# Context loaded behind the modulation weights, its square sums placed between the products of the second pool tile

## The chip, the cores and the metric

One Trainium2 chip (trn2), one core. A time is the device time of one execution in microseconds (us). Before the change, the median of 3 runs is 3177.02 us (3176.73 to 3177.19).

## The reference

Two networks run one after the other on 512 tokens of width 1024, all in 32-bit floats: a block with gated linear attention, pooling and a mixture of 16 experts, then two layers of attention and feed-forward. Only the start of the first block is touched by the change. What is computed there:

```python
sh1, sc1, gt1, sh2, sc2, gt2 = jnp.split((jax.nn.silu(c) @ ada_w[i] + ada_b[i])[:, None, :], 6, axis=-1)
csh1, csc1, cgt1, csh2, csc2, cgt2 = jnp.split(jax.nn.silu(c_ctx) @ ada_w[i] + ada_b[i], 6, axis=-1)
h_f, h_b = context_states(ctx, norm1_g[i], csh1, csc1, w_in[i], w_decay_up[i], b_decay[i])
x, _, _ = mixer_sublayer(x, norm1_g[i], sh1, sc1, gt1, h_f, h_b, pool_latent, *mix_w)

def rms_norm(x, g):
    xf = x.astype(jnp.float32)
    y = xf * lax.rsqrt(jnp.mean(xf * xf, axis=-1, keepdims=True) + EPS)
    return (y * g.astype(jnp.float32)).astype(x.dtype)

def modulate(x, g, shift, scale):
    return rms_norm(x, g) * (1 + scale) + shift
```

Both the tokens x (512 of them) and the context ctx (256) are normed by their root mean square and then scaled and shifted by vectors from the modulation product. Of the normed tokens, four groups of 128 channels ("pool" tiles) are box-summed over a grid with windows 2, 4, 8 and 16 (`pool_latent`). Keys, values and decay rates are made of tokens and context alike.

## The kernel before, in words

Activations lie transposed: features on the 128 partitions, tokens along the free axis, so that a width of 1024 is KD = 8 tiles. All weights come as one stream of slots of 512 KB (8 tiles of 128x128) which SyncE (SP) loads in a fixed order into a ring of 12 places (`block.sync`). A place is loaded again once TensorE (PE) has told over the semaphore `slot_read` that it has read it; the telling rides on the next product that is neither the last of its tile nor a square sum (`mm`, `free=False`).

The order on every engine is written out by hand, one program for each of `block.tensor`, `block.scalar` (ACT), `block.vector` (DVE) and `block.gpsimd` (POOL). The start of the program, with the names used below:

- **ACT** starts the loads of the small parameters, of x and of the constants, makes the squares of x (`sq`, two buffers), and PE sums them over the partitions with a product with ones (`first_sums(0, T)`, into bank 3). After the fifth square ACT starts the load of the context (`hc`, 1 MB). Logarithm and exponential turn the sums into `rstd`, the reciprocal root. Then ACT does the same for the context (256 wide, sums in bank 4). Behind that, and behind a wait for the turned modulation (`adaT`), it starts two loads for POOL: `inv_d` (the reciprocals of the window counts, 1 MB) and `cs1_d` (masks, 0.5 MB).
- **PE** multiplies the modulation weights (`ada_step`, 16 slots, with two of eight steps ahead of the square sums of x and six behind), then does `first_sums(1, CTX)`, the 8 square sums of the context, then turns the modulation (`adaT`, 4 transposes), and then makes the four pool tiles, `gemm(n1("pool", g), ...)`, 8 products of 128x512 each, with a step of the later modulation behind each (`late_step`, two slots). The keys follow (`gemm2`, each a product of 512 and one of 256 columns per weight tile) as tiles k0 to k3.
- **DVE** multiplies x by its `rstd`, copies the modulation out of its bank, makes scale and shift from the turned one, applies them to `h` (tokens) and `hc` (context), and copies each pool tile out for POOL (`pu[g]`). There are two such buffers, so the copies of pool tiles 2 and 3 first wait until POOL has finished tile 0 and tile 1 (`pooled`). The copies of the key tiles stand behind them in DVE's program.
- **POOL** waits for both loads (`loaded_scan`), and then box-sums the four tiles one after the other.

Products rotate through three banks in the order in which tiles are numbered: ada, adaT, pool 0 to 3, k0 to k3 and so on. A tile can begin once the tile three numbers before it has been copied out (`begin`, `taken1`):

```python
            def begin(n):

                if N[0].base + n >= BANKS:
                    N[0].wait_taken(pe, n - BANKS)
                return N[0].bank(n)
```

So k0 needs the copy of pool 1, k1 that of pool 2, and k2 that of pool 3.

Of the kernel before, what the change touches and what calls it, by code (L numbers as in the profile page):

```python
# [17 lines left out]
ALU = mybir.AluOpType  # L18
# [4 lines left out]
T, D, CTX, MEM = 512, 1024, 256, 256  # L23
KD, TT = D // P, T // P
# [223 lines left out]
def two_blocks(nc, stream, xT_d, ctxT_d, memT_d, pos_d, cst_d, cs1_d, cse_d, inv_d, pr1_d, pr2_d, out_d):  # L248
    ctx = ExitStack()
    with ctx:  # L250
# [13 lines left out]
        sq = sb("sq", [P, 2, T])  # L264
        rstd = sb("rstd", [P, 2, T])
# [3 lines left out]
        bank = ctx.enter_context(nc.psum_tensor("bank", [P, 8, 512], F32))  # L269
# [14 lines left out]
        mods = carve(96, "p (n c) -> p n c", c=2)  # L284
        amp = carve(24, "p (s n) -> p s n", s=3)
# [3 lines left out]
        hc = carve(2048, "p (k t) -> p k t", k=KD)  # L289
# [158 lines left out]
        def c_(name):  # L448
            o, w = CST[name]
            return cst[:, o:o + w]  # L450
# [16 lines left out]
        loaded_x, loaded_cst = sem("loaded_x"), sem("loaded_cst")  # L467
# [4 lines left out]
        made1, taken1 = sem("made1"), sem("taken1")  # L472
# [7 lines left out]
        rstd_made = sem("rstd_made")  # L480
        h_made = sem("h_made")
# [41 lines left out]
        x_squared, x_summed = sem("x_squared"), sem("x_summed")  # L523
# [173 lines left out]
        def _(pe):  # L697
# [35 lines left out]
            W = Weights()  # L733
            N = [None]

            def mm(out, lhsT, rhs, start, stop, loose=False, free=True):
                ins = pe.matmul(out, lhsT, rhs, start=start, stop=stop, skip_group_check=loose)  # L737
                if W.owed and free and not stop:
                    ins.then_inc(slot_read, W.owed)
                    W.owed = 0  # L740
                return ins
# [7 lines left out]
            def gemm(n, rhs, nk, width=T, m=P, normed=None):  # L749

                b = begin(n)
                for k in range(nk):
                    if normed is not None:
                        pe.wait_ge(normed[0], normed[1] + k + 1)
                    ins = mm(b[0:m, 0:width], W.tile(), rhs(k), k == 0, k == nk - 1)
                ins.then_inc(N[0].made_sem, 1)
                W.done()
# [303 lines left out]
            n1 = N[0].no  # L1061
# [6 lines left out]
                return ins  # L1068
            ada_bank = begin(n1("ada"))

            def first_sums(i, width):

                for k in range(KD):
                    pe.wait_ge(x_squared, KD * i + k + 1)
                    mm(bank[:, 3 + i, 0:width], c_("ones"), sq[:, k % 2, 0:width], k == 0, k == KD - 1, free=False
                       ).then_inc(x_summed, 1)
            for k in range(KD):
                ins = ada_step(ada_bank, k)
                if k < KD - 1:
                    W.done()  # L1080
                if k == 1:
                    pe.wait_ge(loaded_cst, 16)
                    first_sums(0, T)
            ins.then_inc(made1, 1)
            W.done()
            first_sums(1, CTX)
            N[0].wait_taken(pe, n1("ada"))
            b = begin(n1("adaT"))
            for q in range(4):
                ins = pe.transpose(b[:, P * q:P * q + P], adar[:, P * q:P * q + P], c_("ident"))  # L1090
            ins.then_inc(made1, 1)
            xh = lambda k: h[:, k, :]
# [8 lines left out]
                    W.done()  # L1101

            for g in range(4):
                gemm(n1("pool", g), xh, KD, normed=(h_made, 0) if g == 0 else None)
                late_step(f"pool{g}")
            pe.wait_ge(h_made, 2 * KD)

# [14 lines left out]
            for i, (src, w) in enumerate(((xh, T), (ch, CTX))):  # L1122
                b = begin(n1("r", i))
                for k in range(KD):
                    ins = mm(b[32 * (k % 4):32 * (k % 4) + 32, 0:w], rates[k][:, 0:32], src(k), k < 4, k >= 4, loose=True)
# [30 lines left out]
            for m in range(6):  # L1156
                b = begin(n1("v", m))
                for k in range(KD):
                    lhs = hc[:, k, P * m:P * m + P] if m < 2 else h[:, k, P * (m - 2):P * (m - 1)]
                    ins = mm(b, lhs, quads[k], k == 0, k == KD - 1)  # L1160
# [3 lines left out]
            for g in range(4):  # L1164
                b = begin(n1("poolw", g))
# [4 lines left out]
            for d in range(1, 4):  # L1170
# [3 lines left out]
                if d == 3:  # L1174
                    pe.wait_ge(late_copied, 2)
                    for i in range(2):
                        for q in range(4):
                            ins = pe.transpose(bank[:, i, P * q:P * q + P], adar_late[:, i, P * q:P * q + P], c_("ident"))
# [11 lines left out]
            for i in range(11):  # L1190
                for dr in range(2):
                    b = begin(kv_no(i, dr))
                    c = i if dr == 0 else (3 - i if i < 4 else 15 - i)
                    r = slice(64 * (c % 2), 64 * (c % 2) + 64)
                    for hh in range(4):
                        half = slice(64 * (hh % 2), 64 * (hh % 2) + 64)
                        ins = mm(b[half, P * (hh // 2):P * (hh // 2) + P],
                                 kdT[c // 8][r, c // 2 % 4, 2 * dr + hh // 2, half],
                                 vall[r, c // 2, P * hh:P * hh + P], True, True, loose=True)
# [70 lines left out]
            for j in range(4):  # L1270
                for k in range(KD):
                    if j == 0 and k == 4:
                        ms_sum("rms_2")
                    ins = mm(bank[:, j, 0:MEM], W.tile(), mem0[:, k, :], k == 0, k == KD - 1)
# [4 lines left out]
            for k in range(KD):  # L1279
                group = slice(32 * (k % 4), 32 * (k % 4) + 32)  # L1280
                ins = mm(bank[group, MS_BANK, :], pr1[:, wro + 32 * k:wro + 32 * k + 32], h[:, k, :], k < 4, k >= 4, loose=True)
            ins.then_inc(parts_made, 1)
            b = begin(n1("logits"))
            pe.wait_ge(parts_copied, 1)
            for m in range(TT):
                ins = mm(b[:, E * m:E * m + E], tmp[:, P * m:P * m + P], p1("stack"), True, True)
            ins.then_inc(made1, 1)
            b = begin(n1("affT"))
            pe.wait_ge(routed, 2)
            for m in range(TT):  # L1290
                ins = pe.transpose(b[0:E, P * m:P * m + P], aff[:, 2, m, :], c_("ident"))
            ins.then_inc(made1, 1)
            for m in range(TT):
                for half in range(2):
                    i = 2 * m + half
# [4 lines left out]
                    for k in range(4):  # L1300
                        ins = pe.transpose(bank[:, 2 + i % 3, P * k:P * k + P], h[:, 4 * half + k, P * m:P * m + P], c_("ident"))  # L1301
                    ins.then_inc(h2k_made, 1)
            quads = [W.tile(4) for _ in range(KD)]
            for m in range(2):
                pe.wait_ge(kv_taken, m + 1)
                for k in range(KD):
                    ins = mm(bank[:, m, :], mem0[:, k, P * m:P * m + P], quads[k], k == 0, k == KD - 1)
                ins.then_inc(kv_made, 1)
            W.done()
            b = begin(n1("slotT"))  # L1310
            pe.wait_ge(routed, 3)
            for m in range(TT):
                ins = pe.transpose(b[:, E * m:E * m + E], slot[:, P * m:P * m + P], c_("ident")[0:E, 0:E])
# [73 lines left out]
            for pair in range(E // 2):  # L1387
# [16 lines left out]
                for half in range(2):  # L1404
                    pe.wait_ge(a_ready, pair * 2 + (half + 1))
                    for k in range(4):
                        ins = pe.transpose(bank[:, 4 + half, P * k:P * k + P],  # L1407
                                           acts[:, P * (4 * half + k):P * (4 * half + k) + P], c_("ident"))
# [16 lines left out]
            for l in range(LAYERS):  # L1425
# [97 lines left out]
                b = bank[:, 0, :]  # L1523
                pe.wait_ge(blocks_made, l + 1)
                for m in range(16):
                    w = W.tile()
                    for i, r in enumerate((slice(0, 64), slice(64, P))):
                        ins = mm(b[r, 0:2 * NCMP], w[:, r], cmpb[i][:, m, :, :], m == 0, m == 15, loose=True)
# [4 lines left out]
                for g, r in enumerate((slice(0, 64), slice(64, P))):  # L1533
                    ins = mm(bank[r, 1, 0:CB], p2("w2k")[0:64, 0:64], cmp_hid[0:64, g, :], True, True, loose=True)
                ins.then_inc(cmp_made, 1)
                for g in range(2):
                    ins = mm(bank[:, 2, 64 * g:64 * g + 64], cmp_hid4[64:P, g, :, :].rearrange("p t c -> p (t c)"),
                             p2("w2v")[64:P, 64:P], True, True, loose=True)
# [31 lines left out]
                b = begin(no("lat"))  # L1570
                for k in range(KD):
                    if k == 4:
                        ms_sum(("q", l))
                    ins = mm(b, W.tile(), xh(k), k == 0, k == KD - 1)
                ins.then_inc(made2, 1)
                W.done()
                for k in range(KD):
                    group = slice(32 * (k % 4), 32 * (k % 4) + 32)
                    ins = mm(bank[group, 0, :], W.tile()[:, 0:32], xh(k), k < 4, k >= 4, loose=True)
# [13 lines left out]
                b = begin(no("kr", 0))  # L1593
# [69 lines left out]
        def _(act):  # L1663
# [23 lines left out]
            N = Numbers(ONE, made1, taken1, 0, 0, ONE_FIXED)  # L1687
            n1 = N.no
# [8 lines left out]
            act.wait_ge(loaded_cst, 16)  # L1697
            for i, (src, width) in enumerate(((x, T), (hc, CTX))):
                if i:
                    act.wait_ge(loaded_x, 32)  # L1700
                for k in range(KD):
                    if KD * i + k >= 2:
                        act.wait_ge(x_summed, KD * i + k - 1)
                    act.activation(sq[:, k % 2, 0:width], src[:, k, :], ACT.Square).then_inc(x_squared, 1)
                    if i == 0 and k == 4:
                        act.dma_start(hc, ctxT_d).then_inc(loaded_x, 16)
                act.wait_ge(x_summed, KD * i + KD)
                act.activation(rstd[:, i, 0:width], bank[:, 3 + i, 0:width], ACT.Ln, bias=c_("eps"), scale=1.0 / D)
                act.drain()
                act.activation(rstd[:, i, 0:width], rstd[:, i, 0:width], ACT.Exp, scale=-0.5).then_inc(rstd_made, 1)  # L1710
            N.wait_made(act, n1("adaT"))
            act.dma_start(yflat[:, 0:2048], inv_d).then_inc(loaded_scan, 16)
            act.dma_start(cs1, cs1_d).then_inc(loaded_scan, 16)

# [85 lines left out]
            for m in range(TT):  # L1800
                for half in range(2):
                    i = 2 * m + half
# [393 lines left out]
        def _(dve):  # L2196
            dr = dve.drain
            N = Numbers(ONE, made1, taken1, 0, 0, ONE_FIXED)
            n1 = N.no
# [50 lines left out]
            for k in range(KD):  # L2250
                dve.tensor_scalar(h[:, k, :], h[:, k, :], amp[:, 0, k:k + 1], mods[:, k, 0:1], ALU.mult, ALU.add
                                  ).then_inc(h_made, 1)
            dve.wait_ge(rstd_made, 2)
            for k in range(KD):
                dve.tensor_tensor(hc[:, k, :], hc[:, k, :], rstd[:, 1, 0:CTX], ALU.mult)
            dr()
            for k in range(KD):
                dve.tensor_scalar(hc[:, k, :], hc[:, k, :], amp[:, 1, k:k + 1], mods[:, k, 1:2], ALU.mult, ALU.add
                                  ).then_inc(h_made, 1)
            dve.wait_ge(zeroed, 2)  # L2260
            for g in range(4):
                N.wait_made(dve, n1("pool", g))
                if g >= 2:
                    dve.wait_ge(pooled, g - 1)
                dve.tensor_copy(pu[g].rearrange("p (r c) -> p r c", r=ROWS)[:, :, 8:72],
                                N.bank(n1("pool", g)).rearrange("p (r c) -> p r c", r=ROWS)).then_inc(taken1, 1)
                dr().then_inc(pool_in, 1)
# [1172 lines left out]
```

## Time and profile before

| | |
|---|---|
| median of 3 runs | 3177.02 us |
| the profiled execution | 3176.86 us |
| its span, first to last instruction | 3175.1 us |
| PE busy | 3096.2 us (98%) |
| DVE busy | 1470.9 us (46%) |
| ACT busy | 685.4 us (22%) |
| POOL busy | 354.1 us (11%) |
| start of the first pool product on PE | 41.62 us |

The span is the time between first and last instruction in the trace; the execution's own time is 1.76 us longer. Positions such as "at 41.62" are microseconds from the span's start. Each 32-bit product shows as two records on PE. The granted clock is given as a share of 2.4 GHz: 1.00 is the upper level, 0.50 the lower (1.2 GHz), and a value between is a mixture over the stretch.

### The profile page before, as it was taken

Reading aid. Unit: us, or ns where it says so; the run is one execution under the profiler, and the core shown is the slowest. Engines: PE = TensorE matmul, PEld = TensorE weight load, DVE = VectorE, ACT = ScalarE, POOL = GpSimd, SP = SyncE. Lnnn points to the kernel's source line nnn. Section 1 sums busy time; section 2 is a strip of 40 time slices with the busy share of each in tenths; the row PEclk is TensorE's granted clock in tenths of the full one; section 3 lists DMA queues with packets and bytes.
Section 4 is the critical chain, followed back from the end, with each engine's and each line's share of the span. In section 5 each row is a group of like instructions: output and inputs, shape, how many; then the busy total and the mean of one; then the engine's idle time right before and its main releaser. Section 6 shows DMA issues by size and latency. Waiting matters only on the chain.

```text
span 3175.1 us, 39259 instructions
## 1 busy us (share of the span) xinstructions
PE 3096.2 (98%) x15590; PEld 2122.0 (67%) x15590; DVE 1470.9 (46%) x2853; ACT 685.4 (22%) x1409; POOL 354.1 (11%) x307
## 2 busy tenths in 40 slices
PE   8999999999999999999999999999989999999998
PEld 2445785444433586766866888857768487588887
DVE  2254663211113656636624554445575565355443
ACT  2041221000002417324021000033371321300000
POOL 4400010000000353110000000001231101100000
PEclk9999999999999999999999999999999999999999
DMA  8241247999997121121222222222202112122221
GB/s 336 102 166 41 80 176 285 409 409 408 410 409 287 54 87 54 47 87 40 87 73 73 80 93 87 101 73 74 93 9 93 60 60 100 54 80 93 80 93 40
DMA packets 120150, 435.27 MB, mean 137 GB/s; under 512 B 13344, under 2 KB 15136, under 8 KB 119200
## 3 DMA queue, kind: packets, MB, share of 16 engines
q1 hardware_dynamic: 114768, 417.91, 35.0%
q10 hardware_dynamic: 5200, 14.84, 1.2%
q8 instruction: 125, 2.05, 0.3%
q14 instruction: 57, 0.47, 0.0%
HBM read 428.50 MB, written 4.19 MB: 136 GB/s over the span
## 4 chain that ended last, share of the span: by engine, by line
PE 91%; DVE 4%; ACT 2%; DMA 1%; issue 1%; DVEq 1%; SPq 0%; ACTq 0%
PE bank L737 90%; DMA ring<-in_stream 1%; PE bank L1462 1%; ACT arena L1893 1%; DVE arena L2871 1%; DVEq L2867 0%; ACT arena L1903 0%; ACT arena L1944 0%; PE bank L1457 0%; DVE arena L2869 0%; DVE arena L2899 0%; PE bank L1407 0%; DVE arena L2453 0%; PE bank L1301 0%; DVE arena L2410 0%
## 5 line engine op out<-in xcount | busy, mean ns | idle before, releaser
L737 PE MATMUL bank<-arena 128*128 128x256 f32 (+11 forms) x5632 | 947.8, 368 | 36.0 <-ACT arena L1893 17.2
L737 PEld LDWEIGHTS bank<-arena 128*128 128x128 f32 (+4 forms) x5632 | 653.0, 172 | 282.0 <-issue 145.0
L737 PE MATMUL bank<-arena,ring 128*128 128x256 f32 (+2 forms) x1952 | 514.5, 418 | 3.1 <-DVE y L2332 1.8
L737 PE MATMUL bank<-h,ring 128*128 128x256 f32 (+2 forms) x1776 | 512.1, 445 | 1.6 <-issue 1.3
L737 PEld LDWEIGHTS bank<-arena,ring 128*128 128x128 f32 (+1 forms) x1952 | 345.5, 185 | 152.1 <-issue 107.9
L737 PEld LDWEIGHTS bank<-h,ring 128*128 128x128 f32 (+1 forms) x1776 | 325.6, 187 | 149.3 <-issue 113.0
L2177 POOL TENSOR_TENSOR sq<-sq 128x512 f32<-128x512 f32 (+1 forms) x67 | 88.4, 1319 | 1767.8 <-ACT sq L1676 1767.8
L737 PE MATMUL bank<-ring,arena 128*64 128x512 f32 (+2 forms) x1120 | 258.3, 602 | 14.9 <-ACT arena L1695 12.3
L737 PE MATMUL bank<-y,arena 128*128 128x256 f32 (+1 forms) x1100 | 247.1, 381 | 0.0
L737 PEld LDWEIGHTS bank<-y,arena 128*128 128x128 f32 x1100 | 208.5, 190 | 31.1 <-issue 3.0
L737 PE MATMUL bank<-y,ring 128*128 128x256 f32 (+1 forms) x752 | 216.6, 442 | 0.0
L737 PEld LDWEIGHTS bank<-ring,arena 128*64 128x64 f32 (+2 forms) x1120 | 81.2, 137 | 174.3 <-issue 151.6
L737 PEld LDWEIGHTS bank<-y,ring 128*128 128x128 f32 x752 | 142.8, 190 | 67.3 <-issue 53.3
L1893 ACT ACTIVATE arena<-bank,arena 128x256 f32<-128x256 f32 (+5 forms) x288 | 142.1, 504 | 128.0 <-DVE arena L2869 75.1
L1676 ACT ACTIVATE sq<-x 128x512 f32<-128x512 f32 x64 | 40.1, 630 | 423.4 <-DVEq L3161 256.8
L737 PE MATMUL bank<-h,arena 128*128 128x256 f32 (+2 forms) x460 | 107.3, 452 | 0.0
L1903 ACT ACTIVATE arena<-bank 128x1024 f32<-128x1024 f32 (+3 forms) x120 | 92.8, 773 | 57.1 <-PE bank L1462 52.3
L2746 DVE TENSOR_TENSOR arena<-arena,bank 128x512 f32<-128x512 f32 x16 | 11.0, 690 | 199.9 <-PE bank L737 199.9
L3171 DVE TENSOR_TENSOR x<-x,bank 128x256 f32<-128x256 f32 x48 | 20.2, 422 | 160.0 <-PE bank L737 159.4
L737 PEld LDWEIGHTS bank<-h,arena 128*128 128x128 f32 (+2 forms) x460 | 67.7, 171 | 28.0 <-issue 19.5
L737 PE MATMUL bank<-ring,h 128*128 128x408 f32 (+1 forms) x192 | 78.2, 548 | 0.0
L737 PE MATMUL bank<-arena,h 128*128 128x256 f32 x352 | 77.5, 378 | 0.0
(341 smaller groups left out, 2834.9 us busy)
## 6 DMA issues: line engine op xcount, KB each, us to landing
ring<-in_stream SPq DMA_DIRECT2D x618, 512.0 KB, 4.8
arena<-in_stream SPq DMA_DIRECT2D x108, 512.0 KB, 13.4
h<-in_stream SPq DMA_DIRECT2D x36, 512.0 KB, 12.0
sig<-in_stream SPq DMA_DIRECT2D x17, 512.0 KB, 12.6
sq<-in_stream SPq DMA_DIRECT2D x17, 512.0 KB, 13.0
x<-in_xT ACTq DMA_DIRECT2D x1, 2048.0 KB, 11.8
arena<-memory_kv ACTq DMA_DIRECT2D x4, 512.0 KB, 6.9
outT<-h ACTq DMA_DIRECT2D x8, 256.0 KB, 2.1
```

What stands on the lines that cost most here:

```text
L737: ins = pe.matmul(out, lhsT, rhs, start=start, stop=stop, skip_group_check=loose)
L1462: ins = pe.transpose(bank[:, 4 + i, at:at + 64], probs[r, n % 3, side, P * b:P * b + P], c_("ident")[r, r])
L1676: act.activation(sq[:, min(k, 1), 0:width], src(k), ACT.Square).then_inc(squared, 1)
L1893: ins = act.activation(probs[:, n % 3, side, c], bank[:, 2 * (n % 2) + side, c], ACT.Exp, bias=nbias[:, n % 4, i:i + 1], accum_out=den[:, ...
L1903: act.activation(probsT[:, n % 2, :, 0:P * u["nb"]], bank[:, 4:6, 0:P * u["nb"]], ACT.Copy).then_inc(turned_out, 1)
L2177: pool.tensor_tensor(sq[:, 0, 0:width], sq[:, 0, 0:width], sq[:, 1, 0:width], ALU.add).then_inc(added, 1)
L2746: dve.tensor_tensor(acts[:, 512 * half:512 * half + 512], sg[:, half, :], bank[:, 2 + half, :], ALU.mult).then_inc(a_ready, 1)
L2871: ins = dve.tensor_reduce(nbias[:, n % 4, 0:4].rearrange("p (g j) -> p g j", g=2), S[:, :, 0:2 * nk].rearrange("p g (j c) -> p g j c", j=2 ...
L3171: dve.tensor_tensor(xq[:, part, :], xq[:, part, :], bank[:, b, 0:H2], ALU.add).then_inc(down_taken, 1)
```

## The change

ACT starts the load of the context later: no longer between the squares of x, but behind the wait for the finished modulation product (`ada`). PE no longer makes the 8 square sums of the context ahead of the transposes; each now follows one of the 8 products of pool tile 1. DVE norms and modulates the context between its copies of pool tile 1 and pool tile 2. ACT's wait for `adaT` ahead of POOL's two loads is gone; the loads stay behind the context's root in ACT's program.

```diff
-            def first_sums(i, width):
-
-                for k in range(KD):
-                    pe.wait_ge(x_squared, KD * i + k + 1)
-                    mm(bank[:, 3 + i, 0:width], c_("ones"), sq[:, k % 2, 0:width], k == 0, k == KD - 1, free=False
-                       ).then_inc(x_summed, 1)
+            def first_sum(i, k, width):
+
+                pe.wait_ge(x_squared, KD * i + k + 1)
+                mm(bank[:, 3 + i, 0:width], c_("ones"), sq[:, k % 2, 0:width], k == 0, k == KD - 1, free=False
+                   ).then_inc(x_summed, 1)
...
             ins.then_inc(made1, 1)
             W.done()
-            first_sums(1, CTX)
             N[0].wait_taken(pe, n1("ada"))
...
             for g in range(4):
-                gemm(n1("pool", g), xh, KD, normed=(h_made, 0) if g == 0 else None)
+                if g == 1:
+                    b = begin(n1("pool", g))
+                    for k in range(KD):
+                        ins = mm(b, W.tile(), xh(k), k == 0, k == KD - 1)
+                        if k == KD - 1:
+                            ins.then_inc(made1, 1)
+                        first_sum(1, k, CTX)
+                    W.done()
+                else:
+                    gemm(n1("pool", g), xh, KD, normed=(h_made, 0) if g == 0 else None)
                 late_step(f"pool{g}")
...
                 if i:
+                    N.wait_made(act, n1("ada"))
+                    act.dma_start(hc, ctxT_d).then_inc(loaded_x, 16)
                     act.wait_ge(loaded_x, 32)
...
-                    if i == 0 and k == 4:
-                        act.dma_start(hc, ctxT_d).then_inc(loaded_x, 16)
...
-            N.wait_made(act, n1("adaT"))
             act.dma_start(yflat[:, 0:2048], inv_d).then_inc(loaded_scan, 16)
             act.dma_start(cs1, cs1_d).then_inc(loaded_scan, 16)
...
-            dve.wait_ge(rstd_made, 2)
-            for k in range(KD):
-                dve.tensor_tensor(hc[:, k, :], hc[:, k, :], rstd[:, 1, 0:CTX], ALU.mult)
-            dr()
-            for k in range(KD):
-                dve.tensor_scalar(hc[:, k, :], hc[:, k, :], amp[:, 1, k:k + 1], mods[:, k, 1:2], ALU.mult, ALU.add
-                                  ).then_inc(h_made, 1)
             dve.wait_ge(zeroed, 2)
             for g in range(4):
+                if g == 2:
+                    dve.wait_ge(rstd_made, 2)
+                    for k in range(KD):
+                        dve.tensor_tensor(hc[:, k, :], hc[:, k, :], rstd[:, 1, 0:CTX], ALU.mult)
+                    dr()
+                    for k in range(KD):
+                        dve.tensor_scalar(hc[:, k, :], hc[:, k, :], amp[:, 1, k:k + 1], mods[:, k, 1:2], ALU.mult, ALU.add
+                                          ).then_inc(h_made, 1)
                 N.wait_made(dve, n1("pool", g))
```

The order of the instructions on PE, from the modulation products (ring, arena) to the third pool tile. "h,ring 128x512" is a product of a pool tile, "sq,cst 128x256" a square sum of the context, "cst,arena" a transpose. Before:

```order
L737 MATMUL bank<-ring,arena 32x512 x24
L737 MATMUL bank<-sq,cst 128x256 x8
L1090 MATMUL bank<-cst,arena 128x128 x4
L737 MATMUL bank<-h,ring 128x512 x8
L737 MATMUL bank<-ring,arena 32x512 x4
```

And with the change:

```order
L737 MATMUL bank<-ring,arena 32x512 x24
L1089 MATMUL bank<-cst,arena 128x128 x4
L737 MATMUL bank<-h,ring 128x512 x8
L737 MATMUL bank<-ring,arena 32x512 x4
L737 MATMUL bank<-h,ring 128x512
L737 MATMUL bank<-sq,cst 128x256
L737 MATMUL bank<-h,ring 128x512
L737 MATMUL bank<-sq,cst 128x256
L737 MATMUL bank<-h,ring 128x512
```

The transposes follow the modulation products directly, and products of pool tile 1 alternate with square sums (eight pairs, of which two and a half are shown).

The order on ACT, from the root of x's sums to POOL's two loads. Before:

```order
L1710 ACTIVATE rstd<-rstd 128x512
L1704 ACTIVATE sq<-arena 128x256 x8
L1708 ACT_TABLE_LOAD
L1708 ACTIVATE rstd<-bank,cst 128x256
L1710 ACT_TABLE_LOAD
L1710 ACTIVATE rstd<-rstd 128x256
L1712 DMA y<-in_inv 128x2048
L1713 DMA arena<-in_cs 128x1024
```

And with the change:

```order
L1718 ACTIVATE rstd<-rstd 128x512
L1709 DMA arena<-in_ctxT 128x2048
L1714 ACTIVATE sq<-arena 128x256 x8
L1716 ACT_TABLE_LOAD
L1716 ACTIVATE rstd<-bank,cst 128x256
L1718 ACT_TABLE_LOAD
L1718 ACTIVATE rstd<-rstd 128x256
L1719 DMA y<-in_inv 128x2048
L1720 DMA arena<-in_cs 128x1024
```

The context's load has moved to the place between the two roots; the loads of `inv` and `cs` stand behind the context's root in both.

## Rows read from the trace of the kernel before

**Rows 1.** The page: busy time and share of the span of each engine.

```profile
PE 3096.2 (98%) x15590; PEld 2122.0 (67%) x15590; DVE 1470.9 (46%) x2853; ACT 685.4 (22%) x1409; POOL 354.1 (11%) x307
```

**Rows 2.** Chain that ended last, 0 to 130: start, us, what.

```profile
27.16 6.95 DMA ring<-in_stream
```

**Rows 3.** Timeline of PE: start, us, engine, line, operation, tiles, shape [idle before].

```profile
35.14 4.75 PE L737 MATMUL bank<-sq,cst 128*128 128x256 f32 x16
39.72 0.60 PE L1090 MATMUL bank<-cst,arena 128*128 128x128 f32 x4
41.62 7.10 PE L737 MATMUL bank<-h,ring 128*128 128x512 f32 x16 [1.30 <-issue]
48.66 1.07 PE L737 MATMUL bank<-ring,arena 128*32 128x512 f32 x8
...
80.80 3.63 PE L737 MATMUL bank<-arena,ring 128*128 128x256 f32 x16
...
85.36 7.13 PE L737 MATMUL bank<-h,ring 128*128 128x512 f32 x16
...
159.04 3.60 PE L737 MATMUL bank<-y,arena 128*128 128x512 f32 x8
```

**Rows 4.** Timeline of DVE, 28 to 77.

```profile
28.62 4.91 DVE L2230 TENSOR_TENSOR h<-x,rstd 128x512 f32<-128x512 f32 x8 [21.08 <-ACT rstd L1710]
35.25 0.69 DVE L2203 COPY arena<-bank 128x512 f32<-128x512 f32 x1 [1.73 <-PE bank L737]
40.36 0.19 DVE L2234 TENSOR_TENSOR arena<-bank,arena 128x32 f32<-128x32 f32 x1 [4.41 <-PE bank L1090]
...
44.63 2.77 DVE L2255 TENSOR_TENSOR arena<-arena,rstd 128x256 f32<-128x256 f32 x8
47.48 2.68 DVE L2258 TENSOR_SCALAR arena<-arena 128x256 f32<-128x256 f32 x8
...
76.28 0.69 DVE L2265 COPY arena<-bank 128x512 f32<-128x512 f32 x1 [10.71 <-POOL y L2087]
```

**Rows 5.** Timeline of ACT and its DMA queue, 40 to 42.

```profile
40.44 0.47 ACT L1708 ACTIVATE rstd<-bank,cst 128x256 f32<-128x256 f32 x1
...
41.40 0.46 ACTq L1713 DMA_DIRECT2D arena<-in_cs  x1
```

**Rows 6.** Timeline of POOL: first operations of tiles 0 and 2, last of tile 3.

```profile
50.95 1.24 POOL L2061 TENSOR_TENSOR arena<-arena 128x632 f32<-128x632 f32 x1 [44.76 <-DMA arena<-in_cs]
...
76.14 3.92 POOL L2061 TENSOR_TENSOR arena<-arena 128x632 f32<-128x632 f32 x3
...
118.79 1.10 POOL L2087 TENSOR_TENSOR y<-y,arena 128x512 f32<-128x512 f32 x1
```

**Rows 7.** DMA issues, 0 to 130: tiles, queue, count, KB each, median us to landing.

```profile
ring<-in_stream SPq DMA_DIRECT2D x55, 512.0 KB, 6.4
...
arena<-in_ctxT ACTq DMA_DIRECT2D x1, 1024.0 KB, 7.9
y<-in_inv ACTq DMA_DIRECT2D x1, 1024.0 KB, 6.6
...
arena<-in_cs ACTq DMA_DIRECT2D x1, 512.0 KB, 9.4
```

**Rows 8.** Stretches: length, busy PE, PEld, DVE, ACT, POOL, granted clock, DMA share, GB/s.

```profile
50.00:55.00 5.00, 5.00 (x13) 2.18 (x12) 0.75 (x2) 0.00 (x0) 3.66 (x4) 1.00 1.03 411
55.00:60.00 5.00, 5.00 (x19) 1.73 (x18) 0.69 (x1) 0.00 (x0) 4.71 (x3) 1.00 0.41 156
```

**Rows 9.** The same view for two stretches with a lower clock.

```profile
475.00:485.00 10.00, 8.29 (x40) 7.34 (x41) 7.46 (x19) 4.83 (x9) 0.00 (x0) 0.66 0.01 2
2306.00:2314.00 8.00, 5.46 (x52) 3.50 (x54) 3.94 (x8) 6.92 (x16) 5.55 (x5) 0.79 0.20 67
```

**Rows 10.** Timeline of PE in and before those two stretches.

```profile
473.82 1.04 PE L737 MATMUL bank<-arena,tmp 128*128 128x16 f32 x8 [0.90 <-DVE tmp L2651]
476.71 1.01 PE L1291 MATMUL bank<-cst,arena 128*16 128x128 f32 x4 [1.86 <-DVE arena L2665]
...
2308.54 1.93 PE L737 MATMUL bank<-arena 64*128 64x512 f32 x4 [2.83 <-ACT arena L1893]
```

More of the change, by code:

```diff
@@ L1082, in _ @@
                     pe.wait_ge(loaded_cst, 16)
-                    first_sums(0, T)
+                    for i in range(KD):
+                        first_sum(0, i, T)
             ins.then_inc(made1, 1)
             W.done()
-            first_sums(1, CTX)
             N[0].wait_taken(pe, n1("ada"))
```

## The prediction

> **What bounds the kernel now.** I read the page first. TensorE is busy for 98% of the span [rows 1], so whatever shifts its program shifts the end, and an engine beside it matters only where TensorE waits for it. Then the chain of waits for the first 130 us. Up to 34.11 it is the stream of weights: the load of the last modulation slot, issued at 27.16, takes 6.95 us [rows 2]. From 41.62 it is TensorE alone. Between the two lie, on TensorE's timeline, the 8 square sums of the context (35.14 to 39.72, 4.6 us, since each waits for ACT's square), the transposes (0.60) and 1.30 us of waiting for the modulated tokens [rows 3]. After that I read the three engines beside it, for what each has to spare. POOL begins when its loads have landed, at 50.95, and needs until 76.14 for the first two tiles [rows 6]; DVE's copy of pool tile 3 waited for that and ran from 76.28 to 76.97 [rows 4]; and TensorE needs this copy for tile k2, which it began at 85.36 [rows 3]. POOL's path thus has 8.3 us to spare. It is the number on which the forecast turns.
>
> **Context behind the modulation weights.** The context is 1.05 MB, and the DMA engines were saturated (share 1.03, 411 GB/s as late as 50 to 55) [rows 8]. Taken out from ahead of the last modulation slots, it frees 1.05 MB / 411 GB/s = 2.6 us: the last slot lands at 31.5 instead of 34.1, and the products of it, which ended 1.03 us behind the landing, at 32.6. The bounds are 0 (the slot is issued at 27.16 and waits for something else) and 2.6; I take 2.6, since the engines were full.
>
> DVE then is late next: its 8 products of x and the root end at 28.62 + 4.91 = 33.5 [rows 4], and the copy of the modulation stands behind them. Copy 0.69, transposes 0.60 and the 1.30 us to the first pool product [rows 3, 4], with some 0.1 of handing over, give 36.2 for the first pool product instead of 41.62: **5.4 us sooner**. The order shows nothing else between.
>
> **The square sums inside pool tile 1.** Eight products of 256 columns take 80.80's 3.63 us for eight [rows 3], all of it weights and columns that TensorE must now pass in a dense stretch: **3.6 us later** from there on. Pool tile 0 takes 7.04 and its late step 0.99 [rows 3], so tile 1 begins at 44.2 and, at 7.04 + 3.6, ends at 54.9. ACT keeps up: the context is issued at 32.6, lands by the old 7.9 us [rows 7] at 40.5, and from then on a square (0.43) is due only every 1.33 us. The slack before TensorE would wait for it is 3 us. By TensorE alone the change is worth 5.4 - 3.6 = 1.8 us, and k2 could begin at 83.6.
>
> **DVE's context work** (2.77 + 2.68 us) [rows 4] moves behind the root, to about 57.4 to 62.9. Keys need it only after pool tile 3, at 72: no cost. The copy of pool tile 2 behind it waits for POOL anyway, as before.
>
> **POOL's two loads.** They stand behind the context's root on ACT's queue. Removing the wait for the turned modulation gives nothing, as the root comes last. Before, the logarithm began at 40.44 and the second load was issued at 41.40, 0.96 later [rows 5]. Now the last sum ends at 54.9, so the logarithm begins at 55.1 and the second load is issued at 56.05. How long it takes no row shows for this moment. It took 9.4 us in full queues [rows 7]; 1.57 MB for both loads at 411 GB/s are 3.8, which is the floor. Before, the engines were busy for another 0.41 x 5 = 2 us after 55 [rows 8], with these 3.8 us of loads still among their work; now they are nearly idle by 55, but three ring slots are asked for just behind. I take 6.2, near the 6.6 of the first load and the 6.4 median of a ring slot [rows 7], and keep 3.8 and 9.4. POOL begins at 62.4 instead of 50.95, finishes tile 1 after the same 25.2 us at 87.6, DVE's copy ends at 88.4 and **k2 begins at 88.45**. TensorE was ready at 83.6: the stall is 4.85 us, and against 85.36 of before the program is **3.1 us late**. All that the earlier start won is inside this stall, so the result no longer depends on it except through the moment of the last sum.
>
> Behind k2 nothing gives the 3.1 us back: POOL ended at 119.9 and would at 131.4, and its tiles are needed at 159 [rows 3, 6]; the rest follows TensorE.
>
> **TensorE's clock.** The rows show what a silence does here. After 2.83 us of waiting, up to 2308.54, the granted clock over 2306 to 2314 was 0.79: 0.21 x 8 / 0.5 = 3.4 us at the lower level of 1.2 GHz [rows 9, 10]. After waits of 0.90 and 1.86 us round 1.04 us of products, it was 0.66 over 475 to 485: 6.8 us at the lower level [rows 9, 10]. Half of such a stretch is lost where it lies under dense products: 1.7 or at most 3.4 us, nothing if it falls wholly into the silence. A stall of 4.85 us is longer than either silence, so I put **1.7 us** on it, the value of the nearest row (one silence, then dense work). The Trainium skill ("TensorE: Matmul & The Clock Gate", Part 1) says the same as a rule: the throttled state is the default and only activity releases it. By it the sum has this term; without it the sum ends at +3.1. The trace agrees, with 0.79 and 0.66.
>
> **The sum**: -5.4 + 3.6 + 4.85 + 1.7 = +4.8 us. The profiled execution took 3176.86 us, which gives 3181.7; that execution lies 0.16 below the median of the runs (3177.02), so this is +0.15%. A measurement of this kernel can tell about 0.2% from no change, 6.35 us: the forecast is no change that can be told, and slightly slower in the records.
>
> **Rivals.**
> - *The clock does not fall in the stall* (the lower stretch ends before k2 begins): +3.1, 3180.0. For it: where the fall begins within a silence varies in the rows. Against: two shorter silences cost clock.
> - *The clock falls at the start too.* Between 32.6 and 36.2 TensorE has only the transposes: silences of 1.7 and 1.3 us, much like the 0.90 and 1.86 ahead of 476.71 [rows 10]. Then pool tile 0 loses 1.7 to 3.4 us, the last sum and POOL's loads move with it one for one, and the result is 3183.4 to 3185.1. Against: these silences are the shorter sum.
> - *POOL's loads are slow, and the kernel is measurably slower.* The place is the landing of the masks. If they take the old 9.4 us, POOL begins 3.2 us later: +8.0, 3184.9. It decides from 7.8 us of load on. For it: three ring slots are issued at the same time. Against: the backlog of before is gone.
> - *The modulation products end no sooner* (the change does not do what its first half says): the first pool product is at 37.9, everything is 1.7 later, 3183.4. Against: the saturated engines.
> - *POOL's lateness is covered*: TensorE never waits and the 1.8 us are won, 3175.1. It would need POOL to begin by 57.5, 1.5 us after the issue, less than the floor of 3.8. Even with the sums free the gain could not pass 5.4 us, so a gain over 0.2% has almost no case.
>
> **How the numbers follow.** Forecast 0.41; no clock loss 0.15; clock loss at both places 0.20; slow loads 0.12; no sooner landing 0.08; covered 0.04. The range runs from the second case with loads 2 us quicker (3178.2) to the two upper cases (3185.0). Slower by over 0.2% (past 3183.4) takes most of the third and fourth case and half of the fifth, with some mixtures: 0.28. Faster by over 0.2%: 0.01. The rest, 0.71, is within 0.2%.
>
> **What would show it.** Right: the first pool product near 36.2; square sums between the products of tile 1 without waits; POOL's first operation near 62.4, released by the load of the masks; TensorE idle for some 5 us ahead of the product of k2 near 88.4, released by DVE's copy; a granted clock below 1.00 just behind it. Wrong: POOL beginning before 58, or no idle time ahead of k2 (then the path I follow is not the one that decides); an idle stretch inside pool tile 1 (the context came too late); or time lost at a place past 130 us, where I foresee none.

## The result and the profile after

| | before | with the change |
|---|---|---|
| median | 3177.59 us (8 runs, 3175.5 to 3179.5) | 3185.53 us (8 runs, 3184.0 to 3187.5) |
| ratio, 95% interval | | 1.0026 [1.0016, 1.0036] |
| the profiled execution, its span | 3176.86, 3175.1 us | 3187.50, 3185.7 us |

The change makes the kernel 7.9 us slower, a little past the 0.2% that a measurement tells. The forecast was 3181.7 us with a range from 3178.2 to 3185.0, so the time lies 0.5 us above the range. The profiled execution is the slowest of its eight, and is 10.6 us behind that of before; of these, 8.2 us are reached by 100.5 us, and the rest is told below.

The timeline of TensorE (start, us, engine, line, operation, tiles, shape, idle before), from the end of the modulation to k3:

```profile
32.45 1.05 PE L737 MATMUL bank<-ring,arena 128*32 128x512 f32 x4 [0.30 <-DMA ring<-in_stream]
35.09 0.66 PE L1089 MATMUL bank<-cst,arena 128*128 128x128 f32 x4 [1.58 <-DVE arena L2210]
37.05 8.80 PE L737 MATMUL bank<-h,ring 128*128 128x512 f32 x16 [1.30 <-issue]
45.78 1.07 PE L737 MATMUL bank<-ring,arena 128*32 128x512 f32 x8
...
56.77 0.59 PE L737 MATMUL bank<-sq,cst 128*128 128x256 f32 x2
...
84.94 1.07 PE L737 MATMUL bank<-ring,arena 128*32 128x512 f32 x8
91.96 8.71 PE L737 MATMUL bank<-h,ring 128*128 128x512 f32 x16 [5.96 <-DVE arena L2273]
100.50 3.63 PE L737 MATMUL bank<-arena,ring 128*128 128x256 f32 x16
```

The first pool product comes at 37.05 instead of 41.62 [rows 3]. Most of that is the 4.6 us of square sums that no longer stand ahead of it; the modulation products end at 33.50 instead of 35.21, 1.7 us sooner, which is what the later load of the context does. Then TensorE stands still for 5.96 us ahead of k2, which begins at 91.96 instead of 85.36. The next tile, k3, begins at 100.50 and did so at 92.33 before: 8.2 us late. Both tiles behind a silence take 8.7 to 8.8 us instead of 7.1.

Who released k2 stands on the timelines of DVE and POOL:

```profile
34.35 0.69 DVE L2210 COPY arena<-bank 128x512 f32<-128x512 f32 x1
...
91.12 0.69 DVE L2273 COPY arena<-bank 128x512 f32<-128x512 f32 x1 [13.77 <-POOL y L2094]
```
```profile
65.83 1.24 POOL L2068 TENSOR_TENSOR arena<-arena 128x632 f32<-128x632 f32 x1 [59.63 <-DMA arena<-in_cs]
...
90.98 3.92 POOL L2068 TENSOR_TENSOR arena<-arena 128x632 f32<-128x632 f32 x3
```

POOL begins at 65.83, 14.9 us later than before [rows 6], released by the masks, and needs the same 25.15 us for its first two tiles. DVE's copy of pool tile 3 follows it, and TensorE follows the copy. The start of this chain is on ACT and its DMA queue:

```profile
57.40 0.47 ACT L1716 ACTIVATE rstd<-bank,cst 128x256 f32<-128x256 f32 x1 [0.86 <-PE bank L737]
57.93 1.28 ACT L1718 ACT_TABLE_LOAD   x1
57.98 0.34 ACTq L1719 DMA_DIRECT2D y<-in_inv  x1
58.35 0.46 ACTq L1720 DMA_DIRECT2D arena<-in_cs  x1
```

The loads are issued 17 us later than before [rows 5]. Their own time fell, as the DMA issues show (0 to 130 us; count, KB, us to landing), but less than I had put:

```profile
arena<-in_ctxT ACTq DMA_DIRECT2D x1, 1024.0 KB, 9.9
y<-in_inv ACTq DMA_DIRECT2D x1, 1024.0 KB, 4.9
...
arena<-in_cs ACTq DMA_DIRECT2D x1, 512.0 KB, 7.4
```

The stretches (length; busy PE, PEld, DVE, ACT, POOL; granted clock; DMA share; GB/s) show why, and what the silences cost:

```profile
60.00:65.00 5.00, 5.00 (x13) 2.09 (x11) 4.92 (x16) 0.00 (x0) 0.00 (x0) 1.00 1.00 413
```
```profile
34.00:42.00 8.00, 5.61 (x12) 2.62 (x13) 5.21 (x13) 0.00 (x0) 0.00 (x0) 0.79 1.02 415
88.00:98.00 10.00, 6.04 (x11) 2.72 (x12) 1.72 (x3) 0.00 (x0) 9.05 (x9) 0.66 0.35 131
```

From 60 to 65 the DMA engines were full again: the two loads and the ring slots behind tile 1 came together. At the start the granted clock fell for 0.21 x 8 / 0.5 = 3.4 us, at the stall for 0.34 x 10 / 0.5 = 6.8 us, both at the lower level of 1.2 GHz.

**The 2.4 us behind 100.5.** They are the balance of several places that the change does not touch, at which the clock fell for a different length in the two profiled executions. First the execution with the change catches up. At the waits of [rows 10] near 476 (485 with the change) it is at 1.2 GHz for 3.4 us (0.83 over 483 to 493), that of before for 6.8 [rows 9]. So the lag shrinks from 8.18 to 6.82 us by the next wait, with the change

```profile
506.30 0.46 PE L737 MATMUL bank<-arena 128*128 128x128 f32 x2 [1.73 <-DVE arena L2700]
```

and before:

```profile
499.48 0.59 PE L737 MATMUL bank<-arena 128*128 128x128 f32 x2 [1.73 <-DVE arena L2692]
```

Of what it then loses again, 0.75 us up to 1057 were not traced; the other 3 us go at two places. One is a wait of 2.83 us for ACT in the first layer's attention (its like in the second layer is the last of [rows 10]); with the change the granted clock over ten microseconds around it was

```profile
1240.00:1250.00 10.00, 7.17 (x64) 4.48 (x62) 4.80 (x8) 7.46 (x17) 5.56 (x5) 0.66 0.18 54
```

so 6.8 us at the lower level, and before 3.4:

```profile
1232.00:1242.00 10.00, 8.13 (x94) 5.36 (x94) 6.14 (x11) 8.50 (x19) 6.60 (x6) 0.83 0.12 42
```

The other is a wait of 2.09 us, behind which the clock fell in this execution (0.79 over 1062 to 1070) and not in that of before:

```profile
1064.59 1.23 PE L737 MATMUL bank<-arena 64*128 64x256 f32 x4 [2.09 <-ACT arena L1900]
```
```profile
1057.02 0.70 PE L737 MATMUL bank<-arena 64*128 64x256 f32 x4 [2.09 <-ACT arena L1893]
```

At these two rows the lag is 7.57 us, behind them, at the first layer's wait of 2.83 us, it is 9.21, and at that of the second layer 10.53. The same waits stand in both kernels and in all experiments. Over the nine profiles, the clock falls behind the wait of 2.09 us in three (the change, experiments 4 and 7) and stays up in six. At the first layer's wait of 2.83 us it is low for 3.4 us in five (before, experiments 1, 2, 6 and 7), for 6.8 in three (the change, 4 and 5) and not at all in one (3). So I take these 2.4 us for scatter between executions. The medians differ by 7.9, near the 8.2 reached at 100.5.

### The profile page after: what moved, and what is told of

The parts are those of the page before. It is cut to its first block, busy times and chain, and to the rows that moved or that the text cites. A ratio compares the mean times of both kernels' runs of the same rounds, so it can differ in the third digit from the quotient of the medians.

```text
span 3185.7 us, 39259 instructions
## 1 busy us (share of the span) xinstructions
PE 3099.9 (97%) x15590; PEld 2124.5 (67%) x15590; DVE 1468.9 (46%) x2853; ACT 684.9 (22%) x1409; POOL 352.3 (11%) x307
## 4 chain that ended last, share of the span: by engine, by line
PE 90%; DVE 4%; ACT 2%; issue 2%; DMA 1%; DVEq 1%; POOLq 1%; ACTq 0%; SPq 0%; POOL 0%
PE bank L737 88%; PE bank L1470 1%; DMA ring<-in_stream 1%; ACT arena L1900 1%; DVE arena L2879 1%; DVEq L2875 0%; POOLq L2089 0%; ACT arena L1910 0%; ACT arena L1951 0%; PE bank L1465 0%; DVE arena L2877 0%; DVE arena L2907 0%; PE bank L1415 0%; DVE arena L2461 0%; DVE arena L2418 0%
## 6 DMA issues: line engine op xcount, KB each, us to landing
arena<-in_stream SPq DMA_DIRECT2D x108, 512.0 KB, 13.3
```

## The experiments

Each time is a median, with the ratio to the kernel before run on the same chip. The kernel before took 3177.59 us beside the change, 3177.10 beside experiments 1 to 4 and 3177.01 beside 5 to 7, so differences between runs are given against the own before of each: the change is 7.9 us above it.

**1. POOL's loads ahead of the context's root.**

```diff
                     act.dma_start(hc, ctxT_d).then_inc(loaded_x, 16)
+                    act.dma_start(yflat[:, 0:2048], inv_d).then_inc(loaded_scan, 16)
+                    act.dma_start(cs1, cs1_d).then_inc(loaded_scan, 16)
...
-            act.dma_start(yflat[:, 0:2048], inv_d).then_inc(loaded_scan, 16)
-            act.dma_start(cs1, cs1_d).then_inc(loaded_scan, 16)
```

> POOL's two loads are issued directly behind the context's load, not behind its root. Theory (POOL's late start sets the beginning of tile k2): POOL begins by about 50, TensorE no longer waits ahead of k2, the stall of 6.0 us and the clock lost behind it (1.6 us) are gone, k2 begins near 85 to 86 and the time is 3177 to 3179 us. Rival (the 8 square sums inside the tile, or the order of the transfers, cost the time by themselves): it stays above 3183 us, whatever POOL does.

Measured: 3180.19 us (11 runs), 1.0008 [0.9999, 1.0017], 3.1 us above before. The stall at k2 is gone, and 4.9 us of the 7.9 with it, but the time is 1 us above what I expected. Timelines of TensorE, DVE and POOL:

```profile
36.68 8.53 PE L737 MATMUL bank<-h,ring 128*128 128x512 f32 x16 [1.30 <-issue]
...
75.93 8.80 PE L737 MATMUL bank<-h,ring 128*128 128x512 f32 x16 [2.08 <-issue]
...
89.12 7.13 PE L737 MATMUL bank<-h,ring 128*128 128x512 f32 x16
```
```profile
59.04 5.68 DVE L2265 TENSOR_TENSOR arena<-arena,rstd 128x256 f32<-128x256 f32 x8 [2.01 <-ACT rstd L1720]
64.80 11.03 DVE L2268 TENSOR_SCALAR arena<-arena 128x256 f32<-128x256 f32 x8
```
```profile
49.27 1.24 POOL L2068 TENSOR_TENSOR arena<-arena 128x632 f32<-128x632 f32 x1 [43.09 <-DMA arena<-in_cs]
```

k2 begins at 89.12 without any wait, though not at the expected 85 to 86. For a new wait of 2.08 us stands ahead of k0: with POOL at work from 49.27 on, DVE's two context steps, 2.77 and 2.68 us when DVE is alone [rows 4], take 5.68 and 11.03, and the keys need the context. Behind this wait the clock falls once more: k0 takes 8.80 us instead of 7.13. Experiment 7 takes this up.

**2. The silences filled.** Products into an unused bank, at three places where TensorE waits.

```diff
+            def fill(width):
+                mm(bank[:, 2, 0:width], c_("ones"), x[:, 0, 0:width], True, True, free=False)
+            for w in (512, 256):
+                fill(w)
             N[0].wait_taken(pe, n1("ada"))
...
+            for w in (512,):
+                fill(w)
...
+            for _ in range(6):
+                fill(512)
             gemm2(n1("k", 2))
```

> Adds products of x with ones into an unused bank: 512 and 256 columns ahead of the transposes, 512 behind them, and six of 512 columns ahead of tile k2, all where TensorE would wait. Theory (silences cost clock at both places): pool tile 0 takes 7.1 us instead of 8.8 and k2's first product 7.1 instead of 8.7, so 3.3 us less than the change, near 3182 us, with the same end of the wait for DVE's copy relative to the last square sum. Rival (the clock is not lost because of the silences): both tiles keep their 8.7 to 8.8 us and the time stays at 3185.5 us or rises.

Measured: 3181.37 us (11 runs), 1.0015 [1.0006, 1.0023], 4.3 us above before and so 3.7 below the change. On TensorE:

```profile
37.33 7.11 PE L737 MATMUL bank<-h,ring 128*128 128x512 f32 x16 [0.45 <-issue]
...
84.52 5.42 PE L737 MATMUL bank<-x,cst 128*128 128x512 f32 x12
90.44 7.11 PE L737 MATMUL bank<-h,ring 128*128 128x512 f32 x16 [0.50 <-DVE arena L2281]
```

Both tiles are back at 7.11 us (8.80 and 8.71 with the change), though k2 still has to wait for the same copy. The granted clock was 1.00 over both stretches. So the two tiles give back 3.3 us, which is clock that was lost because TensorE was silent: nothing else about them was altered.

**3. The sums one tile later.** The condition `if g == 1:` around the paired products becomes `if g == 2:`.

> The square sums stand between the products of pool tile 2 instead of tile 1, so the context's root and POOL's loads come about 8.1 us later while TensorE has the same work. Theory (POOL's start sets k2): the wait ahead of k2 grows by 8 us to about 14 and the time goes to 3193 to 3195 us. Rival (the sums' place does not matter): the time stays at 3185.5 us.

Measured: 3192.99 us (4 runs), 1.0050 [1.0036, 1.0064], 15.9 us above before, 8.0 more than the change. POOL begins at 73.85. In place of the expected 14 us of waiting there are 12.3, in two pieces, since k1 now waits too, for the copy of pool tile 2; the products of k1, behind the first piece, take 5.16 us instead of 3.63 at the lower clock, and that is the rest:

```profile
85.44 5.16 PE L737 MATMUL bank<-arena,ring 128*128 128x256 f32 x16 [3.86 <-DVE arena L2273]
90.53 1.07 PE L737 MATMUL bank<-ring,arena 128*32 128x512 f32 x8
100.01 9.80 PE L737 MATMUL bank<-h,ring 128*128 128x512 f32 x16 [8.42 <-DVE arena L2273]
```

k2 begins 8.05 us later than with the change, for sums that stand 8.1 us later and the same work on TensorE. The moment of the last sum sets the time, as long as POOL is the one that k2 waits for.

**4. The context's load put back, the rest of the change kept.**

```diff
-                    N.wait_made(act, n1("ada"))
-                    act.dma_start(hc, ctxT_d).then_inc(loaded_x, 16)
...
+                    if i == 0 and k == 4:
+                        act.dma_start(hc, ctxT_d).then_inc(loaded_x, 16)
```

> The context's load is put back between the squares of x, the rest of the change stays. Theory: the last modulation weights land 2.5 us later again, but DVE's own products hold the copy of the modulation until 33.5 to 34.4, so the first pool product comes only 1.5 to 1.7 us later; POOL's loads then move by the same, and the time is 3187 us. Rival (the later load of the context is what costs, by a collision with the weights of the pool tiles): the time falls to 3182 us or less.

Measured: 3185.86 us (7 runs), 1.0029 [1.0018, 1.0039], 8.8 us above before, 0.8 more than the change and less than the expected 1.5, with intervals that overlap almost wholly. The times don't tell it from no difference. In the trace:

```profile
36.44 0.66 PE L1089 MATMUL bank<-cst,arena 128*128 128x128 f32 x4 [0.80 <-DVE arena L2210]
38.40 8.80 PE L737 MATMUL bank<-h,ring 128*128 128x512 f32 x16 [1.31 <-issue]
```

The first pool product is at 38.40 and k2 at 93.30, 1.35 and 1.34 us later than with the change. So the rival, that the late context costs something, is out. What the later load of the context gains at the first pool product is 1.35 us against the change's own trace and 1.7 against that of experiment 1 (36.68). The silence ahead of the transposes is only half as long here, 0.80 us, and pool tile 0 takes 8.80 us all the same.

**5. The kernel before, with POOL's loads late.** The one edit is made to the kernel before:

```diff
-            N.wait_made(act, n1("adaT"))
+            N.wait_made(act, n1("pool", 1))
             act.dma_start(yflat[:, 0:2048], inv_d).then_inc(loaded_scan, 16)
```

> The kernel before with one edit: ACT starts POOL's two loads only when pool tile 1 is made (56.7 us), instead of when the modulation is turned. Theory (POOL's start has 8.3 us to spare and beyond them moves k2 one for one): POOL begins at about 65, 14 us later, k2 begins 5.8 us late with a wait of the same length ahead of it, 1.6 to 1.7 us of clock are lost behind it, and the time is near 3184.5 us. Rival (the change's cost comes from the moved square sums, not from the loads): the time stays at 3177 us.

Measured: 3185.15 us (9 runs), 1.0025 [1.0015, 1.0034]. It is 8.1 us above before: this one edit costs as much as the whole change. POOL begins at 64.24; TensorE:

```profile
41.84 7.11 PE L737 MATMUL bank<-h,ring 128*128 128x512 f32 x16 [1.31 <-issue]
...
90.40 10.04 PE L737 MATMUL bank<-h,ring 128*128 128x512 f32 x16 [4.75 <-DVE arena L2265]
```

The slack of 8.3 us checks out: POOL is 13.3 us late, k2 5.0. Behind the silence of 4.75 us the tile takes 10.04 instead of 7.1 us, a loss of 2.9 where I had expected 1.6 to 1.7; with the change the longer silence of 5.96 us cost 1.6. The granted clock was 0.66 over 88 to 98 in both, so the lower stretch was 6.8 us long in both, and what differs is how much of it lay under products. The two silences round the transposes are absent here, and so is their loss.

**6. Loads first, and the silences at the start filled.** The edit of experiment 1 and the first three filling products of experiment 2.

> POOL's loads directly behind the context's load, as in the first experiment, and the products into an unused bank where TensorE waits round the transposes. Theory: pool tile 0 takes 7.1 us instead of 8.5, 1.4 to 1.7 us less than the first experiment's 3180.2. The wait of 2.1 us ahead of k0 for DVE's context work, which runs beside POOL, may shift but stays at 1 to 3 us. Expected 3178 to 3179 us. Rival (the wait moves up and takes the gain): 3180 us.

Measured: 3179.07 us (11 runs), 1.0008 [0.9999, 1.0017]. It is 2.1 us above before, 1.0 less than experiment 1, which is below the expected 1.4 to 1.7 and within its scatter. Pool tile 0 took 7.10 us, as expected, but the wait ahead of k0 took nearly all of the time won there, as the rival had it:

```profile
75.67 7.11 PE L737 MATMUL bank<-h,ring 128*128 128x512 f32 x16 [2.93 <-issue]
```

k0 is at 75.67 (75.93 in experiment 1) whatever TensorE won before it, because DVE's second context step ended at 75.57 (75.83). The gain that shows is the clock behind this wait: it fell behind the 2.08 us of experiment 1 and not behind these 2.93 (k0 takes 7.11 us instead of 8.80). That the time came near the expected one is therefore luck.

**7. As 6, and ACT scales and shifts the context.**

```diff
-                        dve.tensor_tensor(hc[:, k, :], hc[:, k, :], rstd[:, 1, 0:CTX], ALU.mult)
-                    dr()
-                    for k in range(KD):
-                        dve.tensor_scalar(hc[:, k, :], hc[:, k, :], amp[:, 1, k:k + 1], mods[:, k, 1:2], ALU.mult, ALU.add
-                                          ).then_inc(h_made, 1)
+                        dve.tensor_tensor(hc[:, k, :], hc[:, k, :], rstd[:, 1, 0:CTX], ALU.mult).then_inc(hc_normed, 1)
...
+            for k in range(KD):
+                act.wait_ge(hc_normed, k + 1)
+                act.activation(hc[:, k, :], hc[:, k, :], ACT.Identity, scale=amp[:, 1, k:k + 1], bias=mods[:, k, 1:2]
+                               ).then_inc(h_made, 1)
```

> As the run with loads first and filling products, and the context's scale and shift (8 operations that took 11.0 us on DVE beside POOL) are done by ACT. Theory (DVE's two context steps were slowed by POOL's operations beside them and held k0 back): the wait ahead of k0 is gone, nothing waits ahead of k2, k2 begins near 84 and the time is 3175 to 3176.5 us, the 1.8 us that the arithmetic of the products leaves. Rival (the 11 us were DVE's own work and would be there on any engine, or another wait takes their place): 3178 us or more.

Measured: 3175.61 us (11 runs), 0.9996 [0.9987, 1.0005]. No wait is left on TensorE between the first pool product and 130 us:

```profile
57.55 6.53 DVE L2276 TENSOR_TENSOR arena<-arena,rstd 128x256 f32<-128x256 f32 x8 [2.01 <-ACT rstd L1727]
```
```profile
62.77 2.57 ACT L1730 ACTIVATE arena<-arena 128x256 f32<-128x256 f32 x5 [0.76 <-DVE arena L2276]
```
```profile
72.29 7.13 PE L738 MATMUL bank<-h,ring 128*128 128x512 f32 x16
...
83.81 7.13 PE L738 MATMUL bank<-h,ring 128*128 128x512 f32 x16
```

k2 is at 83.81, against 85.36 before: 1.55 us sooner, near the 1.8 us that TensorE's own work leaves. The median is 1.4 us below that of before on the same chip, which the interval does not tell from no change. It is the version that does in the trace what the change was after, and against before it is 9.3 us better than the change.

## Why the prediction was wrong

The mechanism was the predicted one: POOL's two loads, behind a root that moved to the end of pool tile 1, start POOL late, and k2 waits for it. Experiment 5 shows it alone, without the rest of the change, and experiment 3 doubles it. What failed is sizes, nearly all on one side: +4.8 us were forecast, and +8.2 were reached by k3 (+7.9 in the medians). Of the 3.8 us between 3181.7 and 3185.53, 0.7 are the execution that the forecast started from (3176.86, where the median beside the change is 3177.59); as a difference to before, the upper end of the range would have been +8.1. The 0.5 us past the range are thus within the scatter, the error of some 3 us in the sum is not. In the order of the prediction's steps, with lengths on TensorE from start to start:

| step | predicted | measured | off by |
|---|---|---|---|
| first pool product | 36.2 | 37.05 | +0.85 |
| length of pool tile 0 | 7.04 | 8.73 | +1.69 |
| late step and pool tile 1 with its sums | 11.7 | 11.5 | -0.2 |
| end of the last sum | 54.9 | 57.3 | +2.4 |
| second load, issue to landing | 6.2 | 7.4 | +1.2 |
| POOL begins | 62.4 | 65.83 | +3.4 |
| POOL's two tiles | 25.2 | 25.15 | 0 |
| k2 begins | 88.45 | 91.96 | +3.5 |
| clock lost behind k2 | 1.7 | 1.6 | -0.1 |

*The step that failed most is the clock at the start.* The text put it at nothing in the sum, had it as a rival with a chance of 0.20 and argued against it that "these silences are the shorter sum". By its own rows they are not: 1.7 and 1.3 us make 3.0, against 0.90 and 1.86, together 2.76, and a single one of 2.83 [rows 10]; they are shorter only than the stall ahead of k2. The silences were 1.58 and 1.30 us round 0.66 us of transposes, much the pattern of 473 to 477 [rows 10], and pool tile 0 took 8.5 to 8.8 us in every profile that had two such silences (the change and experiments 1, 3 and 4, the first of them 0.80 to 1.77 us long) and 7.1 in every one where they were filled (2, 6, 7) or where the square sums stood ahead of the transposes (before, 5). It belonged into the sum: 1.7 us, which pass through the last sum and POOL's loads to k2 one for one. With it the forecast would have been 3183.4.

*The second is the load.* The DMA engines were nearly idle when the loads were issued, as forecast (share 0.17 over 55 to 60). But the three ring slots were asked for 0 to 2 us behind the two loads, and from 60 to 65 the share was 1.00. The prediction named the three slots and priced them too low. An estimate from its own rows would have been near: the two loads and three slots of 512 KB are 3.15 MB, at 411 GB/s 7.7 us from the first issue at 57.98, and the masks landed about 7.8 us behind it (7.4 behind their own). Its rival "POOL's loads are slow" put the deciding point at 7.8 us; alone it did not come about.

*The third, 0.85 us at the start, is not the change's.* DVE's first product with the root of x, which nothing in the change touches but the context's load issued beside it, begins at 28.62 before [rows 4], 29.53 with the change, 28.62 in experiment 7, which loads the context just as late, and 30.13 in experiment 5, which loads it as before. The difference is there earlier still: ACT's third square of x begins at 19.43 before, 20.34 with the change, 19.44 in experiment 7 and 20.50 in experiment 5, in each case ahead of the context's load. It is scatter between executions, and adds to the path up to k2. With all three, 1.7, 1.2 and 0.85, the forecast would have been 3185.4.

Two more sizes were off and cost nothing. The modulation products ended 1.7 us sooner and not 2.6, which was hidden because DVE's own products held the copy back until 34.35. The context's load took 9.9 us and not 7.9, and the slack ahead of the first sum took that. The rest stood: the sums inside tile 1 made no wait, ACT kept up, and in the medians nothing behind k2 gave anything back or took more. The rivals "covered" and "no sooner landing" fell, the latter by the end of the modulation products and by experiment 4.

The prediction also treated its two upper cases as alternatives. They are links of one chain, so their prices add. That is why the range ended at the top of each and not at the sum of both.

## What to carry to other kernels

When a step is moved back on an engine, look at what stands behind it in that engine's queue, not only at who needs its result. Here two DMA issues for POOL stood behind it. They came 17 us later, POOL had 8.3 us to spare, and in place of a gain of 1.8 us there was a loss of 8. Experiment 1 wins back three fifths of that by moving two lines. There the two loads took 12.6 and 14.7 us to land instead of 4.9 and 7.4, behind the context's and with the DMA engines full, but POOL still began 16.6 us sooner, and TensorE waited for no slot.

Terms that hang in one chain must be added into the range's upper end. And a silence of TensorE should be priced twice, its length and the clock behind it, also where it consists of two short ones. The second price is a range and not a number: behind single waits of 2 to 6 us it was anything from 0 to 2.9 us here.

## What the runs showed of the hardware

**DVE beside POOL.** The scale and shift of 8 tiles of 128x256 took DVE 2.68 us alone and 11.03 us beside POOL's sums, 4.1 times as long; the product with the root, with two operands, 2.77 alone and 5.68 to 6.53 beside POOL. POOL's own operations were hardly longer: two of 128x1472 together took 6.54 us with the change and 6.58 in experiment 1, and two of 128x632 2.60 and 2.78. The long ones go in step: in experiment 1 two single scale-and-shift operations of DVE, begun at 65.40 and 68.91, took 3.60 and 3.29 us, and each ended some 0.15 us behind one of POOL's two long ones, which took 3.37 and 3.07 us and ended at 68.84 and 72.05. ACT did the scale and shift at 0.59 to 0.60 us for each of the eight tiles, or 2.57 for five in a row, while POOL ran; no run has them without POOL beside. The Trainium skill ("SBUF — State Buffer", Who interferes with whom) says that the two share a pair of ports which one holds for a whole instruction, `tensor_scalar` among those that may take it, and that ScalarE never waits there. By it a DVE operation would wait for POOL's long one to end, and the rows agree: POOL lost next to nothing, DVE most, and ACT's eight operations do not differ among themselves. Which ports were held no run here shows.

**The clock.** The same wait of 2.09 us was followed by a lower clock in three of nine profiles; the same wait of 2.83 us by 3.4 us at 1.2 GHz in five, by 6.8 in three and by none in one. Ahead of k0 the clock fell behind 2.08 us (experiment 1) and not behind 2.93 (experiment 6). The same stretch of a program can thus lose 0 or 1.6 us at one place. It may be part of the 3 to 5 us between the fastest and slowest run of one kernel here; which part was not tried.
